# Second gate/up projections, groups 1 to 10, computed as seven block products in place of eight

## The chip, the cores and the metric

The kernel runs on one core of one Trainium2 chip. Its metric is the device time of one execution in microseconds (us), the median of several. The core has five engines that run side by side and meet only at semaphores: TensorE (PE; its weight loads are listed apart as PEld), VectorE (DVE), ScalarE (ACT), GpSimd (POOL) and SyncE (SP, which here only issues DMAs). Operands lie in SBUF; TensorE writes to eight PSUM banks of 128 x 512 float32.

## What is computed

Two transformer blocks follow one another on 512 tokens of width 1024, in float32. Only the feed-forward part of the second block is changed:

```python
D_FF_2 = 2816                                    # 22 tiles of 128
hf = rms_norm_2(x, norm_ffn_g)                   # 512 x 1024
x = x + (silu(hf @ w_ffn_gate) * (hf @ w_ffn_up)) @ w_ffn_down
```

`w_ffn_gate` and `w_ffn_up` are 1024 x 2816 each. A group is 256 columns of the gate and the same 256 of the up matrix, so there are 11 groups.

## The kernel before

**Products in three passes.** Every float32 operand is split into a high part (rounded to TensorE's fp32r format) and a rest, and each 128x128 by 128x512 product is made as three matmuls: rest x high, high x rest, high x high (`tile_products`, L1693). A weight tile goes through a fixed line of work. SyncE loads 128 rows x 512 columns into one of 4 raw slots (`load`, L638), ScalarE copies it, rounded, to one of 8 slots of `w_hi` (`hi`, L897), GpSimd subtracts to get the rest in `w_lo` (`lo`, L688), and TensorE uses it; the raw slot is free after GpSimd, the split slot after TensorE. The activations are split once per norm: h_hi by ScalarE (L986), h_lo by VectorE (L1507).

**The order of the work.** A list (`SCHEDULE`) is walked by every engine, each taking its own part of each step; within an engine the order is fixed, so an instruction that waits holds up all that stand behind it on its engine. For the second gate/up projections (phase `up2`) there is the step `("up", "up2")`: 11 groups of 8 k steps, a k step being four output tiles (two of the gate, two of the up part) of 128 x 512 in four banks. Even and odd groups take banks 0 to 3 and 4 to 7. The norm's factor rstd is not yet known when group 0 begins; it is put on the products afterwards: VectorE multiplies each bank by rstd (L1281), ScalarE takes silu of the gate tiles (L863), VectorE multiplies by the up tiles (L1301), ScalarE and VectorE split the result into g_hi (L868) and g_lo (L1309), which `down2` reads. rstd itself comes out of the last residual additions, a mean square on TensorE after k step 4 of group 0 (L1651, L1652), and Ln and Exp on ScalarE (L952, L954). The split weights run up to eight k steps ahead of TensorE, one group.

**Around it.** `residual("out2", 3)` comes before (it also fills the eight slots of group 0 of `up2`), `residual("down2", 4)` after.

## Time and profile before

| | |
|---|---|
| median of 3 runs | 1570.14 us (1569.69 to 1572.4) |
| span of the profiled execution | 1569.2 us |
| TensorE busy | 1559.0 us, 99% |
| TensorE weight loads busy | 1258.1 us, 80% |
| VectorE busy | 643.8 us, 41% |
| ScalarE busy | 692.7 us, 44% |
| GpSimd busy | 754.0 us, 48% |

The runs are timed without the profiler; the profile is one more execution, and 0.94 us lie between its span and the median of the runs. "Busy" for TensorE counts from the start of a matmul to its modelled end, and the next one starts before that, so the pace of a stream of matmuls is read from their starts.

### The profile page before, as it was taken

The numbers are of one execution on the slowest core, as the hardware profiler recorded it, in microseconds if no ns is written. First come the engines' busy times: TensorE is split into PE (matmuls) and PEld (weight loads), VectorE is DVE, ScalarE is ACT, GpSimd is POOL, SyncE is SP. The second block draws the span as 40 slices with busy tenths as digits, with TensorE's granted clock in tenths as the row PEclk, the third lists the DMA queues.
The fourth block names the chain that finished last, engine by engine and source line by source line (L and its number), as shares of the span: only waits on it lengthen the run. The fifth ranks groups of instructions, "written<-read, shape, count | busy, mean of one in ns | idle before, by whom it ended". The sixth has DMA issues, their size and how long they took to land.

```text
span 1569.2 us, 23311 instructions
## 1 busy us (share of the span) xinstructions
PE 1559.0 (99%) x8022; PEld 1258.1 (80%) x8022; DVE 643.8 (41%) x1081; ACT 692.7 (44%) x1194; POOL 754.0 (48%) x577
## 2 busy tenths in 40 slices
PE   8999999999999999999999999999999999999999
PEld 7877777888888888888877887778888888888887
DVE  5344465244355444220488544542442222210234
ACT  5565445334544444332543644754353333322342
POOL 6632475543644454444487433334544444444441
...
DMA packets 103352, 145.60 MB, mean 93 GB/s; under 512 B 11109, under 2 KB 57166, under 8 KB 103134
## 3 DMA queue, kind: packets, MB, share of 16 engines
...
## 4 chain that ended last, share of the span: by engine, by line
PE 97%; DVE 1%; DMA 0%; issue 0%; ACT 0%; SPq 0%; DVEq 0%; ACTq 0%
PE bank L1693 88%; PE bank L1601 2%; PE bank L1630 2%; PE bank L1618 2%; PE bank L1848 1%; DMA xtok<-in_x 0%; PE bank L1679 0%; DVE h_lo L1443 0%; PE bank L1871 0%; PE bank L1888 0%; PE bank L1748 0%; PE bank L1824 0%; PE bank L1882 0%; PE bank L1909 0%; PE bank L1825 0%
## 5 line engine op out<-in xcount | busy, mean ns | idle before, releaser
L688 POOL TENSOR_TENSOR w_lo<-w_raw,w_hi 128x512 fp32r<-128x512 f32 x516 | 697.6, 1361 | 784.8 <-ACT w_hi L897 784.2
L897 ACT ACTIVATE w_hi<-w_raw 128x512 fp32r<-128x512 f32 x516 | 320.0, 630 | 660.8 <-PE bank L1693 590.7
L1693 PE MATMUL bank<-h_hi,w_lo 128*128 128x512 f32 x1244 | 489.0, 393 | 1.5 <-DVE hgate L1159 1.4
L1693 PE MATMUL bank<-h_hi,w_hi 128*128 128x512 f32 x1244 | 484.4, 389 | 0.0
L1693 PE MATMUL bank<-h_lo,w_hi 128*128 128x512 f32 x1244 | 484.2, 389 | 0.0
L1693 PEld LDWEIGHTS bank<-h_hi,w_lo 128*128 128x128 f32 x1244 | 233.6, 188 | 52.8 <-issue 2.6
L1693 PEld LDWEIGHTS bank<-h_hi,w_hi 128*128 128x128 f32 x1244 | 233.5, 188 | 49.3
L1693 PEld LDWEIGHTS bank<-h_lo,w_hi 128*128 128x128 f32 x1244 | 233.7, 188 | 47.1
L1281 DVE TENSOR_TENSOR bank<-bank,rstd 128x512 f32<-128x512 f32 x88 | 60.1, 700 | 261.4 <-PE bank L1693 261.4
L1693 PE MATMUL bank<-g_hi,w_lo 128*128 128x512 f32 x352 | 137.0, 389 | 0.0
L1693 PE MATMUL bank<-g_hi,w_hi 128*128 128x512 f32 x352 | 136.9, 389 | 0.0
L1693 PE MATMUL bank<-g_lo,w_hi 128*128 128x512 f32 x352 | 136.9, 389 | 0.0
L1182 DVE TENSOR_TENSOR xT<-bank,xT 128x512 f32<-128x512 f32 x32 | 22.1, 689 | 205.7 <-PE bank L1693 203.4
L1693 PEld LDWEIGHTS bank<-g_hi,w_lo 128*128 128x128 f32 x352 | 66.1, 188 | 13.8
L1693 PEld LDWEIGHTS bank<-g_lo,w_hi 128*128 128x128 f32 x352 | 66.1, 188 | 13.7
L1693 PEld LDWEIGHTS bank<-g_hi,w_hi 128*128 128x128 f32 x352 | 66.1, 188 | 13.6
L1693 PE MATMUL bank<-w_lo,h_hi 128*128 128x512 f32 x184 | 73.5, 399 | 0.4 <-DVE fk L1156 0.4
L1693 PE MATMUL bank<-w_hi,h_hi 128*128 128x512 f32 x184 | 71.8, 390 | 0.0
L1693 PE MATMUL bank<-w_hi,h_lo 128*128 128x512 f32 x184 | 71.7, 390 | 0.0
L1290 DVE SCALAR_TENSOR_TENSOR acc<-bank,vec,acc 128x511 f32<-128x511 f32 x88 | 62.9, 746 | 13.3 <-ACT acc L852 8.1
L813 ACT ACTIVATE work<-work,mneg 128x128 f32<-128x128 f32 (+2 forms) x64 | 35.9, 561 | 37.7 <-DVEq L1264 36.9
L1693 PE MATMUL bank<-mix_hi,w_lo 128*128 128x512 f32 x128 | 49.8, 389 | 0.0
...
## 6 DMA issues: line engine op xcount, KB each, us to landing
w_raw<-in_w_in SPq DMA_DIRECT2D x168, 256.0 KB
...
```

Of the source, the lines that this page charges most:

```text
L688: e.tensor_tensor(w_lo[:, pos % SPLIT_SLOTS, :], w_raw[:, pos % RAW_SLOTS, :], w_hi[:, pos % SPLIT_SLOTS, :].bitcast(F32), ALU.subtract).t ...
L813: ins = e.activation(ring, ring, ACT.Exp, scale=-1.0, bias=mneg[:, k, j:j + 1], accum_out=rsum[:, k, j:j + 1])
L897: e.activation(w_hi[:, pos % SPLIT_SLOTS, :], w_raw[:, r, :], ACT.Copy).then_inc(hi_full, 1)
L1182: e.tensor_tensor(xT[:, j, :], bank, xT[:, j, :], ALU.add).then_inc(x_ready, 1)
L1281: e.tensor_tensor(ps[banks + n][:, :], ps[banks + n][:, :], rstd[:, :], ALU.mult).then_inc(q["scaled"], 1)
L1290: e.scalar_tensor_tensor(out=o, in0=ps[banks + n][:, 0:S - shift], scalar=vec[:, conv_col(tap, col, n // 2)], in1=o, op0=ALU.mult, op1=ALU ...
L1601: mm = e.matmul(banks[h][:, at:at + n], qk1[qn][r, pair, qb * P:n], qk1[kn][r, pair, 0:n], start=True, stop=True)
L1618: mm = e.matmul(bank[64 * h:64 * h + 64, c * P:S], vtok[vn][:, c, d], probs_t[kind][:, h, c, c * P:S], start=c == 0, stop=c == TB - 1, ski ...
L1630: mm = e.transpose(bank[:, o:o + P], work[(2 * j + h) % 4][:, c * P:(c + 1) * P], ident[:, :])
L1693: mm = e.matmul(ps[banks + n][:, :], l, r, start=k == 0 and i == 0, stop=k == p.kc - 1 and i == 2)
L1848: mm = e.matmul(o, k_[:, h, k0:k0 + 32], q, start=True, stop=True, skip_group_check=True)
```

## The change

Group 0 of `up2` stays as it was, but is now alone in its phase. For groups 1 to 10 the step `("seven", "up2")` is added. The product of a pair of 128-row blocks of the weights (columns: gate 256, up 256) with the matching pair of blocks of the activations (tokens: two halves of 256) is a 2x2 block product; it is made by Strassen's scheme in Winograd's form with seven products of half-size blocks in place of eight. Names, as in the diff:

- A *stage* j is one pair of k blocks of one group: 4 stages to a group, 40 in all (`STAGES`). A stage has seven products of 2 column tiles x 3 matmuls of 128x128 by 128x256, 42 matmuls, in the order M1, M2, M6, M7, M4, M5, M3. They add up over the group's four stages in seven banks (M1 in 4, M2 in 5, M6 in 6, M7 in 0, M4 in 1, M5 in 2, M3 in 3). All groups use these same seven banks.
- Of a stage's weights four raw blocks are loaded (each 128 x 256, its own DMA) and four block sums made of them (`weight_sums`, three VectorE instructions, into `wsum`). Three raw blocks and the four sums are split: high parts on ScalarE (`weights_hi` 128x768, `sums_hi` 128x1024), the rests of the raw blocks on VectorE (`weights_lo`, 128x768), those of the sums on GpSimd (`rests_sums`, 128x1024). Stages alternate between two halves of `w_hi` and `w_lo`, and `stage_free` waits until TensorE has used the stage two before.
- The activations are now multiplied by gain and rstd first (`normed`), and four block sums of each pair of k blocks are made (`quarter_sums`: two of the four on GpSimd, two on VectorE) and split (`quarters_hi`, `rests_a`, `rests_b`), once, beside group 0 and the first stages.
- After a group's last stage ScalarE copies M1 out (`first_product`), VectorE makes the outputs from the seven banks (`combine`, seven instructions), ScalarE takes silu, VectorE the product of gate and up, ScalarE g_hi (`g_parts`) and GpSimd g_lo (`rests_g`, 128x1024).
- The mean square moves from k step 4 to k step 1 of group 0, and the load of `ptok` from behind `up2` to the second half of `down2`. After the last stage the first eight slots of `down2` are split by lines of their own at the end of `seven_act` and `seven_pool`.

Here `halves`, `stage_slots`, `raw_stage` and `xa` only give views of buffers (two token halves; the half of `w_hi`/`w_lo` and of `w_raw` that a stage has; the k pair's four blocks in `h_hi`/`h_lo`), `seven_wait` waits for a semaphore's count, `stage_used` for TensorE's end of a stage, and `seven_free` (left out) for the copy or the combine that has read a bank.

```diff
-    ("up2", 8, 11), ("down2", 22, 2), ("pproj", 2, 2), ("pgate", 8, 2))]
+    ("up2", 8, 1), ("down2", 22, 2), ("pproj", 2, 2), ("pgate", 8, 2))]
...
+WIDE = 11
+DEEP = DC // 2
+HALF = S // 2
+STAGES = (WIDE - 1) * DEEP
+PRODUCTS = (("M1", ("A", 0), 1, 4), ("M2", ("A", 1), 2, 5), ("M6", ("B", 0), 6, 6), ("M7", ("B", 1), 5, 0),
+            ("M4", ("A", 2), 7, 1), ("M5", ("A", 3), 4, 2), ("M3", ("B", 2), 3, 3))
+COMBINED = {"M2": 2, "M6": 1, "M7": 3, "M4": 4, "M5": 6, "M3": 7}
...
+    s.append(("seven", "up2"))
...
+        def stage_free(e, j):
+            if j < 2:
+                slots_used(e, "up2", 0, (3, 7)[j])
+            else:
+                stage_used(e, j - 2)
...
+            def load_stage(j):
+                if j < 2:
+                    e.wait_ge(hi_full, PH["up2"].slot0 + (6, 8)[j])
+                    e.wait_ge(lo_full, PH["up2"].slot0 + (6, 8)[j])
+                else:
+                    seven_wait(e, "wr_hi", j - 1)
+                    seven_wait(e, "wr_lo", j - 1)
+                    seven_wait(e, "wsum", 3 * (j - 1))
+                g, q = 1 + j // DEEP, j % DEEP
+                raw = raw_stage(j)
+                for i, (name, k) in enumerate((("up", 0), ("gate", 0), ("gate", 1), ("up", 1))):
+                    r = slice((2 * q + k) * P, (2 * q + k + 1) * P)
+                    e.dma_start(raw[:, i, :], a[f"w_ffn_{name}_2"][0][r, g * HALF:(g + 1) * HALF]).then_inc(sv[f"raw{j % 2}"], 16)
...
+        def quarter_sums(e, q, link, done):
+            t = quarters[q % 2]
+            a21, a11, a12, a22, s1, s2, s3, s4 = (t[:, i, :] for i in range(8))
+            seven_wait(e, "hn", 2 * q + 2)
+            e.tensor_tensor(s3, a11, a21, ALU.subtract)
+            link(e.tensor_tensor(s1, a21, a22, ALU.add))
+            link(e.tensor_tensor(s2, s1, a11, ALU.subtract))
+            e.tensor_tensor(s4, a12, s2, ALU.subtract).then_inc(done, 1)
+        def seven_pool(e, lo):
...
+            def rests_b(q):
+                seven_wait(e, "x_hi", 2 * q + 2)
+                e.tensor_tensor(xb_lo[q][:, :, :], quarters[q % 2][:, 5:8, :], xb_hi[q][:, :, :].bitcast(F32),
+                                ALU.subtract).then_inc(sv["xb_lo"], 1)
+            def rests_sums(j):
+                seven_wait(e, "ws_hi", j + 1)
+                e.tensor_tensor(stage_slots(w_lo, j)[:, 4:8, :], wsum[j % 2][:, :, :],
+                                stage_slots(w_hi, j)[:, 4:8, :].bitcast(F32), ALU.subtract).then_inc(sv["ws_lo"], 1)
+            def rests_g(g):
+                e.wait_ge(up_sem["hi"], UP1["hi"] + 2 * g + 2)
+                e.tensor_tensor(g_lo[:, 2 * g:2 * g + 2, :], acc[:, 0:2, :], g_hi[:, 2 * g:2 * g + 2, :].bitcast(F32),
+                                ALU.subtract).then_inc(up_sem["lo"], 2)
+            quarter_sums(e, 0, link, sv["sum_pool"])
+            rests_b(0)
+            rests_sums(0)
+            quarter_sums(e, 1, link, sv["sum_pool"])
+            rests_b(1)
+            rests_b(2)
+            rests_sums(1)
+            rests_b(3)
+            for j in range(STAGES):
+                if 1 <= j < STAGES - 1:
+                    rests_sums(j + 1)
+                if j % DEEP == 0 and j:
+                    rests_g(j // DEEP)
+            ahead = PH["down2"].slot0
+            for k in range(4):
+                lo(ahead + k, ahead + k)
+            rests_g(WIDE - 1)
+            for k in range(4, SPLIT_SLOTS):
+                lo(ahead + k, ahead + k)
+        pool_links = [0]
...
+        def seven_act(e, hi, sum_first, root, uses):
+            def quarters_hi(q):
+                seven_wait(e, *(("sum_pool", q + 1) if q < 2 else ("sum_dve", q - 1)))
+                slots_used(e, "up2", 0, 2 * q + 1)
+                t = quarters[q % 2]
+                e.activation(xa(h_hi, q), t[:, 1:5, :], ACT.Copy).then_inc(sv["x_hi"], 1)
+                e.activation(xb_hi[q][:, :, :], t[:, 5:8, :], ACT.Copy).then_inc(sv["x_hi"], 1)
+            def weights_hi(j):
+                stage_landed(e, j)
+                stage_free(e, j)
+                e.activation(stage_slots(w_hi, j)[:, 1:4, :], raw_stage(j)[:, 1:4, :], ACT.Copy).then_inc(sv["wr_hi"], 1)
+            def sums_hi(j):
+                seven_wait(e, "wsum", 3 * (j + 1))
+                e.activation(stage_slots(w_hi, j)[:, 4:8, :], wsum[j % 2][:, :, :], ACT.Copy).then_inc(sv["ws_hi"], 1)
+            def first_product(g):
+                seven_wait(e, "done", 7 * (g - 1) + 1)
+                e.wait_ge(up_sem["lo"], UP1["lo"] + 2 * g)
+                e.activation(acc[:, 0:2, 0:HALF], halves(ps[4][:, :]), ACT.Copy).then_inc(sv["m1"], 1)
+            def silu(g):
+                seven_wait(e, "comb", 7 * (g - 1) + 4)
+                e.activation(acc[:, 0:2, :], acc[:, 0:2, :], ACT.Silu).then_inc(up_sem["silu"], 1)
+            def g_parts(g):
+                e.wait_ge(up_sem["prod"], UP1["prod"] + g + 2)
+                e.activation(g_hi[:, 2 * g:2 * g + 2, :], acc[:, 0:2, :], ACT.Copy).then_inc(up_sem["hi"], 2)
+            sum_first(BEHIND["up2"])
+            root(BEHIND["up2"])
+            uses("silu")
+            quarters_hi(0)
+            weights_hi(0)
+            sums_hi(0)
+            quarters_hi(1)
+            quarters_hi(2)
+            for n in range(2):
+                e.wait_ge(up_sem["scaled"], UP1["scaled"] + n + 1)
+                e.activation(acc[:, n, :], ps[n][:, :], ACT.Silu).then_inc(taken["a"], 1)
+            weights_hi(1)
+            sums_hi(1)
+            for n in range(2):
+                e.wait_ge(up_sem["prod"], UP1["prod"] + n + 1)
+                e.activation(g_hi[:, n, :], acc[:, n, :], ACT.Copy).then_inc(up_sem["hi"], 1)
+            quarters_hi(3)
+            for j in range(STAGES):
+                if 1 <= j < STAGES - 1:
+                    weights_hi(j + 1)
+                if j % DEEP == 0 and j:
+                    silu(j // DEEP)
+                if 1 <= j < STAGES - 1:
+                    sums_hi(j + 1)
+                if j % DEEP == 0 and j:
+                    g_parts(j // DEEP)
+                if j % DEEP == DEEP - 1:
+                    first_product(1 + j // DEEP)
+            ahead = PH["down2"].slot0
+            stage_used(e, STAGES - 2)
+            for k in range(4):
+                hi(ahead + k, ahead + k)
+            silu(WIDE - 1)
+            stage_used(e, STAGES - 1)
+            for k in range(4, 6):
+                hi(ahead + k, ahead + k)
+            g_parts(WIDE - 1)
+            for k in range(6, SPLIT_SLOTS):
+                hi(ahead + k, ahead + k)
...
+        def seven_dve(e, sum_rest, link):
+            def normed(q):
+                t = quarters[q % 2]
+                if q >= 2:
+                    seven_wait(e, "x_hi", 2 * q - 2)
+                    seven_wait(e, "xa_lo", q - 1)
+                    seven_wait(e, "xb_lo", q - 1)
+                for i, o in enumerate((t[:, 1::-1, :], t[:, 2:4, :])):
+                    c = 2 * q + i
+                    gain = 8 * BEHIND["up2"] + c
+                    e.scalar_tensor_tensor(out=o, in0=halves(xT[:, c, :]), scalar=vec[:, gain:gain + 1], in1=halves(rstd[:, :]),
+                                           op0=ALU.mult, op1=ALU.mult).then_inc(sv["hn"], 1)
+            def rests_a(q):
+                seven_wait(e, "x_hi", 2 * q + 1)
+                e.tensor_tensor(xa(h_lo, q), quarters[q % 2][:, 1:5, :], xa(h_hi, q).bitcast(F32), ALU.subtract).then_inc(sv["xa_lo"], 1)
+            def weight_sums(j):
+                stage_landed(e, j)
+                if j >= 2:
+                    seven_wait(e, "ws_lo", j - 1)
+                raw, t = raw_stage(j), wsum[j % 2]
+                e.tensor_tensor(t[:, 0:2, :], raw[:, 0:4:3, :], raw[:, 1::-1, :], ALU.subtract).then_inc(sv["wsum"], 1)
+                seven_wait(e, "wsum", 3 * j + 1)
+                e.tensor_tensor(t[:, 2, :], raw[:, 3, :], t[:, 0, :], ALU.subtract).then_inc(sv["wsum"], 1)
+                seven_wait(e, "wsum", 3 * j + 2)
+                e.tensor_tensor(t[:, 3, :], t[:, 2, :], raw[:, 2, :], ALU.subtract).then_inc(sv["wsum"], 1)
+            def weights_lo(j):
+                seven_wait(e, "wr_hi", j + 1)
+                e.tensor_tensor(stage_slots(w_lo, j)[:, 1:4, :], raw_stage(j)[:, 1:4, :],
+                                stage_slots(w_hi, j)[:, 1:4, :].bitcast(F32), ALU.subtract).then_inc(sv["wr_lo"], 1)
+            def combine(g, at, o, first, bank, op, product):
+                seven_wait(e, "done", 7 * (g - 1) + product)
+                e.tensor_tensor(o, first, halves(ps[bank][:, :]), op).then_inc(sv["comb"], 1)
+                seven_wait(e, "comb", 7 * (g - 1) + at)
+            def product(g):
+                e.wait_ge(up_sem["silu"], UP1["silu"] + g)
+                e.tensor_tensor(acc[:, 0:2, :], acc[:, 0:2, :], acc[:, 2:4, :], ALU.mult).then_inc(up_sem["prod"], 1)
+            sum_rest(BEHIND["up2"])
+            e.wait_ge(rstd_ready, BEHIND["up2"] + 1)
+            normed(0)
+            weight_sums(0)
+            rests_a(0)
+            normed(1)
+            weights_lo(0)
+            weight_sums(1)
+            rests_a(1)
+            normed(2)
+            quarter_sums(e, 2, link, sv["sum_dve"])
+            for n in range(4):
+                tile_ready(e, "up2", 0, n)
+                e.tensor_tensor(ps[n][:, :], ps[n][:, :], rstd[:, :], ALU.mult).then_inc(up_sem["scaled"], 1)
+            for n in range(2):
+                e.wait_ge(up_sem["scaled"], UP1["scaled"] + n + 3)
+                e.wait_ge(taken["a"], taken_before("up2", 0, "a") + n + 1)
+                e.tensor_tensor(acc[:, n, :], ps[2 + n][:, :], acc[:, n, :], ALU.mult).then_inc(taken["d"], 1)
+                e.wait_ge(taken["d"], taken_before("up2", 0, "d") + n + 1)
+                e.nop().then_inc(up_sem["prod"], 1)
+            weights_lo(1)
+            weight_sums(2)
+            rests_a(2)
+            for n in range(2):
+                e.wait_ge(up_sem["hi"], UP1["hi"] + n + 1)
+                e.tensor_tensor(g_lo[:, n, :], acc[:, n, :], g_hi[:, n, :].bitcast(F32), ALU.subtract).then_inc(up_sem["lo"], 1)
+            normed(3)
+            quarter_sums(e, 3, link, sv["sum_dve"])
+            rests_a(3)
+            for j in range(STAGES):
+                if 1 <= j < STAGES - 1:
+                    weights_lo(j + 1)
+                if j % DEEP == 0 and j:
+                    product(j // DEEP)
+                if j % DEEP < DEEP - 1:
+                    if 1 <= j < STAGES - 2:
+                        weight_sums(j + 2)
+                    continue
+                g = 1 + j // DEEP
+                lower, upper = (acc[:, 2:4, c] for c in (slice(0, HALF), slice(HALF, S)))
+                gate_1, gate_2 = (acc[:, 0:2, c] for c in (slice(0, HALF), slice(HALF, S)))
+                seven_wait(e, "m1", g)
+                combine(g, 1, lower, gate_1, 6, ALU.add, 3)
+                combine(g, 2, gate_1, gate_1, 5, ALU.add, 2)
+                combine(g, 3, upper, lower, 0, ALU.add, 4)
+                if j < STAGES - 2:
+                    weight_sums(j + 2)
+                combine(g, 4, gate_2, upper, 1, ALU.subtract, 5)
+                combine(g, 5, lower, lower, 2, ALU.add, 6)
+                combine(g, 6, upper, upper, 2, ALU.add, 6)
+                combine(g, 7, lower, lower, 3, ALU.add, 7)
+            product(WIDE - 1)
...
+            def seven_products(j):
+                g, q = 1 + j // DEEP, j % DEEP
+                hi_, lo_ = stage_slots(w_hi, j), stage_slots(w_lo, j)
+                for i, (name, (part, block), w, b) in enumerate(PRODUCTS):
+                    if i == 0:
+                        seven_wait(e, "wr_lo", j + 1)
+                    if i == 2:
+                        seven_wait(e, "ws_lo", j + 1)
+                    if g == 1 and i in (0, 2):
+                        seven_wait(e, "xa_lo" if i == 0 else "xb_lo", q + 1)
+                    if q == 0:
+                        if g > 1:
+                            seven_free(e, b, g - 1)
+                        elif b >= 4:
+                            e.wait_ge(bank_free[b], USE[("up2", b)][1])
+                        else:
+                            tile_taken(e, "up2", 0, b)
+                    x_hi, x_lo = ((xa(h_hi, q), xa(h_lo, q)) if part == "A" else (xb_hi[q], xb_lo[q]))
+                    x_hi, x_lo = x_hi[:, block, :], x_lo[:, block, :]
+                    for n in range(2):
+                        c, o = slice(n * P, (n + 1) * P), ps[b][:, n * HALF:(n + 1) * HALF]
+                        e.matmul(o, lo_[:, w, c], x_hi, start=q == 0 and n == 0, stop=False, skip_group_check=True)
+                        e.matmul(o, hi_[:, w, c], x_lo, start=False, stop=False, skip_group_check=True)
+                        mm = e.matmul(o, hi_[:, w, c], x_hi, start=False, stop=q == DEEP - 1, skip_group_check=True)
+                    if q == DEEP - 1:
+                        mm.then_inc(sv["done"], 1)
+                    elif i == len(PRODUCTS) - 1:
+                        mm.then_inc(sv["used"], 1)
...
+                elif x == ("up", "up2"):
+                    for k in range(DC):
+                        slot("up2", 0, k, 0, lambda n: tile_taken(e, *previous_group("up2", 0), n))
+                        if k == 1:
+                            mean_square(BEHIND["up2"])
+                elif what == "seven":
+                    for j in range(STAGES):
+                        seven_products(j)
```

## Rows read from the trace of the kernel before

**Rows 1.** Page, parts 1 and 4: engines' busy time, and the chain of waits.
```profile
PE 1559.0 (99%) x8022; PEld 1258.1 (80%) x8022; DVE 643.8 (41%) x1081; ACT 692.7 (44%) x1194; POOL 754.0 (48%) x577
...
PE 97%; DVE 1%; DMA 0%; issue 0%; ACT 0%; SPq 0%; DVEq 0%; ACTq 0%
```

**Rows 2.** Windows: busy us (instructions) of each engine, PE clock, DMA share, GB/s.
```profile
8.00:11.40 3.40, 3.40 (x18) 3.40 (x18) 0.00 (x0) 2.56 (x5) 0.00 (x0) 0.50 0.91 351
...
1145.10:1166.90 21.80, 21.80 (x98) 18.04 (x97) 6.96 (x9) 11.99 (x18) 14.94 (x11) 1.00 0.41 121
1166.90:1384.50 217.60, 217.60 (x962) 180.18 (x961) 54.47 (x81) 73.46 (x121) 104.18 (x80) 1.00 0.33 99
```

**Rows 3.** Timeline, TensorE (start us, length us): up2 starts, its pace, down2 starts.
```profile
1145.12 0.39 PE L1693 MATMUL bank<-h_hi,w_lo 128*128 128x512 f32 x1
...
1199.97 0.39 PE L1693 MATMUL bank<-h_hi,w_lo 128*128 128x512 f32 x1
...
1203.82 0.39 PE L1693 MATMUL bank<-h_hi,w_hi 128*128 128x512 f32 x1
...
1384.93 0.39 PE L1693 MATMUL bank<-g_hi,w_lo 128*128 128x512 f32 x1
```

**Rows 4.** Timeline, TensorE near the end: matmuls with 256 columns (L1679).
```profile
1553.62 0.28 PE L1679 MATMUL bank<-w_lo,h_hi 128*128 128x256 f32 x1
...
1554.34 0.40 PE L1693 MATMUL bank<-w_lo,h_hi 128*128 128x512 f32 x1
```

**Rows 5.** VectorE by line and form (busy us, mean ns | idle before); one line's min/median/max.
```profile
L1281 DVE TENSOR_TENSOR bank<-bank,rstd 128x512 f32<-128x512 f32 x88 | 60.1, 700 | 261.4 <-PE bank L1693 261.4
...
L1137 DVE TENSOR_TENSOR otok<-otok,xback 128x512 f32<-128x512 f32 x7 | 4.8, 692 | 0.2
...
L1137 DVE TENSOR_TENSOR otok<-otok,xback 128x256 f32<-128x256 f32 x2 | 0.8, 424 | 0.1
...
L1342 DVE TENSOR_TENSOR hE<-hb x6: 1201/1475/3310, 794.9 to 849.6; 128x1024 f32<-128x1024 f32 x6
```

**Rows 6.** GpSimd: one line's min/median/max ns; a form's mean ns.
```profile
L751 POOL TENSOR_TENSOR hK<-hk,hE x6: 2423/3370/3916, 801.4 to 853.7; 128x1024 f32<-128x1024 f32 x6
...
L736 POOL TENSOR_TENSOR work<-work,after 128x256 f32<-128x256 f32 x8 | 6.1, 787 | 0.0
```

**Rows 7.** Timeline, VectorE and GpSimd, 808 to 814 us: two inputs in SBUF on both.
```profile
808.53 2.14 DVE L1355 TENSOR_TENSOR hQ<-hq,hE 128x1024 f32<-128x1024 f32 x1
809.54 3.39 POOL L751 TENSOR_TENSOR hK<-hk,hE 128x1024 f32<-128x1024 f32 x1
...
810.70 3.31 DVE L1342 TENSOR_TENSOR hE<-hb 128x1024 f32<-128x1024 f32 x1
```

**Rows 8.** Timeline, GpSimd and VectorE, 1135 to 1138 us: the same with 512 columns.
```profile
1135.36 1.63 POOL L688 TENSOR_TENSOR w_lo<-w_raw,w_hi 128x512 fp32r<-128x512 f32 x1 [1.33 <-ACT w_hi L897]
...
1135.77 1.77 DVE L1527 TENSOR_TENSOR work<-work,work 128x512 f32<-128x512 f32 x1
```

**Rows 9.** Timeline, both engines, 1165 us: VectorE with one input in PSUM.
```profile
1165.56 2.67 DVE L1281 TENSOR_TENSOR bank<-bank,rstd 128x512 f32<-128x512 f32 x4 [8.94 <-PE bank L1693]
1165.58 1.30 POOL L688 TENSOR_TENSOR w_lo<-w_raw,w_hi 128x512 fp32r<-128x512 f32 x1 [1.42 <-ACT w_hi L897]
```

**Rows 10.** ScalarE by line and form: copies of 512 and 1024 columns, from SBUF and PSUM.
```profile
L897 ACT ACTIVATE w_hi<-w_raw 128x512 fp32r<-128x512 f32 x516 | 320.0, 630 | 660.8 <-PE bank L1693 590.7 <-DMA w_raw<-in_w_ffn_up 42.3 <-DMA w_raw<-in_w_in 20.8
...
L904 ACT ACT_TABLE_LOAD x16 | 20.5, 1283 | 1.1 <-PEq L1925 0.8
...
L863 ACT ACTIVATE acc<-bank 128x512 f32<-128x512 f32 x22 | 11.8, 587 | 0.0
...
L929 ACT ACTIVATE x_squares<-xtok 128x1024 f32<-128x1024 f32 x4 | 4.2, 1057 | 4.7 <-DMA xtok<-in_x 4.5
```

**Rows 11.** Timeline, 1147 to 1153 us: last square added, GpSimd's rests, a load and its landing.
```profile
1147.53 2.40 DVE L1527 TENSOR_TENSOR work<-work,work 128x512 f32<-128x512 f32 x2
1147.95 4.37 POOL L688 TENSOR_TENSOR w_lo<-w_raw,w_hi 128x512 fp32r<-128x512 f32 x3 [10.96 <-ACT w_hi L897]
...
1150.02 0.38 SPq L638 DMA_DIRECT2D w_raw<-in_w_ffn_up  x1
...
1152.15 0.63 ACT L897 ACTIVATE w_hi<-w_raw 128x512 fp32r<-128x512 f32 x1 [1.41 <-DMA w_raw<-in_w_ffn_up]
```

88 lines of the change are left out of this document (73 added, 15 removed).

## The prediction

> **What bounds the kernel now.** I read the page's busy times and the chain of waits first: TensorE is busy 99% of the span and 97% of the chain is its own; no other engine reaches 50% [rows 1]. The stretch that the change touches, groups 1 to 10 of `up2`, shows the same in the windows: 217.6 us, TensorE without a gap, VectorE at work for 54, ScalarE for 73, GpSimd for 104 [rows 2]. So TensorE's pace is the price of everything before, and its columns are what the change cuts. The starts on the timeline give that pace: 3.85 us for 17 steps, 0.2265 us for a matmul with 512 columns [rows 3]; near the end six matmuls with 256 columns take 0.72 us, 0.120 us each, which is more than half of 0.2265 [rows 4]. The phase runs from 1145.12 to 1384.93 us [rows 3].
>
> **TensorE's part.** A group had 8 x 4 x 3 = 96 matmuls, 21.75 us. It gets 4 stages of 42 with 256 columns, 168 x 0.120 = 20.16 us (5.04 a stage, 0.72 a product). An eighth of the columns goes, but 72 more matmuls come: 1.6 us a group, 16 us in ten, is all that there is to gain, if TensorE still never waits.
>
> By the Trainium skill (TensorE: Matmul & The Clock Gate, Back-to-back issue gap) 256 and 512 columns cost 262 and 518 cycles, 109 and 216 ns at 2.4 GHz; by that the gain would be an estimated 24 us. The trace has 120 and 226 ns [rows 3, 4], and the measurement decides.
>
> **The others' part of a group.** Durations: VectorE needs 0.69 us for 512 columns, 0.42 for 256, 1.20 to 1.24 for 1024 [rows 5], so about 0.95 for 768 (between its neighbours), and 0.03 us more where it waits for its own last result [rows 5]. GpSimd needs 2.42 us for 1024 columns alone and 0.79 for 256 [rows 6]. ScalarE needs 0.63 for 512, 1.06 for 1024, 0.59 from PSUM [rows 10], so about 0.85 for 768. A group gives ScalarE 4 x (0.85 + 1.06) + 0.59 + 2 x 1.06 = 10.4 us; GpSimd five operations of 1024 columns (four `rests_sums`, one `rests_g`), 12.1; VectorE 4 x 1.6 (`weight_sums`) + 4 x 0.95 (`weights_lo`) + 1.2 (`product`) + 7 x 0.73 (`combine`) = 16.5. Each alone is below 20.16.
>
> They are not alone. Where VectorE and GpSimd both read two operands from SBUF, the timeline shows one waiting for the other's end. VectorE's operation of 808.53 ends at 810.67; GpSimd's, issued at 809.54, ends at 812.93, 2.26 after that; VectorE's next, issued at 810.70, ends at 814.01, 1.08 after GpSimd's, having taken 3.31 for 1.2 us of work [rows 7]. They take turns, and a turn costs about 0.14 less than the operation alone. With 512 columns the same: VectorE ends 0.55 after GpSimd [rows 8]. With one operand in PSUM VectorE isn't held: four of 0.67 beside a rest on GpSimd [rows 9]. Before, there was little of this in `up2`, since what VectorE did there took mostly PSUM operands. Now `weight_sums`, `weights_lo` and `product` have both operands in SBUF, and so has every GpSimd operation. Only the seven combines, which read PSUM, can lie beside GpSimd.
>
> The Trainium skill (SBUF — State Buffer, Who interferes with whom) says that whoever holds the shared port pair keeps it for the whole instruction and the other blocks fully. The trace bears out the turns, but not their full price: by full durations (2.42 and 1.22 in place of 2.26 and 1.08) a group would be an estimated 1.2 us longer than below, some 11 us in all.
>
> **The period of a group.** I lay VectorE's order out from one `product`'s end (0), with n2, n3, n4 the group's later stages and n5, n6 the next group's first two. `weight_sums(n3)` to 1.6; GpSimd takes `rests_g` then (g_hi is ready at 1.1), to 3.9; `weights_lo(n3)` 4.7; GpSimd `rests_sums(n3)` 7.0; `weight_sums(n4)` 8.4; `weights_lo(n4)` 9.4; first third of `weight_sums(n5)` 10.2; GpSimd `rests_sums(n4)` 12.4; the other thirds 13.2; `weights_lo(n5)` 14.1; wait for ScalarE, which has to round the sums of n5 before it copies M1 out (13.2 + 1.06 + 0.59), 14.9; GpSimd's `rests_sums(n5)` lies under the three combines to 17.1; `weight_sums(n6)` 18.7; four combines 21.65; `weights_lo(n6)` 22.6. Silu had to wait for the fourth combine (19.5), the sums of n6 are rounded behind it on ScalarE (21.6), so GpSimd's `rests_sums(n6)` ends at 24.9; `product` 26.0. That is VectorE's own 16.2 (turns shorten it a little), four of GpSimd's five turns at 2.26, and 0.8 for M1. TensorE waits in three places of it: for `weights_lo` of n6 and n3, and in a stage for the rests of sums. Only two stages' weights are held, so it cannot run ahead.
>
> So I take 26.0 us for a group against 21.75. Below it is bounded by 21.5 (two of the four turns fall under combines) and by TensorE's own 20.16; above by 28.3 (the fifth turn is paid for too).
>
> **The start.** Group 0 begins at 1145.12 as before. The last square is added at 1149.93 and GpSimd is in its rests to about 1154 [rows 11]; VectorE's sum_lo takes its turn, 1151.65, so the mean square, now behind k step 1 (1150.56), holds TensorE for 1.1 us, and with its own 0.45 group 0 ends at 1168.5. rstd: two matmuls, then Ln and Exp of 0.6 each [rows 10], 1153.65. Loads land some 2 us after issue [rows 11] and are in time here and later. Everything of q = 0 is done before 1168, and stage 0 runs at once, to 1173.5. But the second quarter's sums wait for `normed(1)` (four operations of 0.79 on GpSimd, one behind the other), which takes turns with `rests_b(0)` and `rests_sums(0)`: GpSimd has them at 1171.6, ScalarE splits them to 1173.6, and VectorE goes through `rests_a(1)` (1174.0), `normed(2)` (1177.05), its own four sums (1178.9), the four scalings (1181.7) and two products (1183.3) of group 0 before `weights_lo(1)`, 1184.4. TensorE waits 10.9 us for stage 1. Next VectorE has `weight_sums(2)`, `rests_a(2)`, g_lo, `normed(3)` and its sums (1194.05); ScalarE must split these (1196.0) before `weights_hi(2)`; `weights_lo(2)` ends at 1199.0. TensorE waits 8.7 us for stage 2 and 0.9 inside it. Stage 3 begins at 1204.9, against 1183.6 with no wait. Without taking turns the same order gives 1196.4; these are the bounds.
>
> **The end.** After the tenth group's last stage TensorE goes on with `down2`; its first four slots are split under that stage (4 x 0.63 on ScalarE, 4 x 1.3 on GpSimd), the rest by two us before they are due, and g_lo of the last group comes 45 us before it is read. I cost it at nothing; uncovered it is some 3 us. The `ptok` load has moved past twelve and more k steps of weights that are loaded ahead: nothing. The table loads of ScalarE (1.28 us each [rows 10]) lie in waits for rstd and for the sums: nothing.
>
> **Sum.** Start of the first group's last stage 1204.9; nine periods of 26.0, 1438.9; its last stage 5.3, 1444.2, where `down2` began at 1384.93: +59.3. On the span of 1569.2 that is 1628.5; 0.94 us lie outside of it in the median; and the waits of 8 to 11 us can cost TensorE some clock: it had 0.50 in an early stretch after it had been idle and 1.00 since [rows 2]. I take 0.6 us for this (bounds 0 and 4: two stretches of that length at half pace). 1630.
>
> **Rivals.** (1) GpSimd's turns hardly hold VectorE, as they fall under combines or in its waits. Layout without turns: start 1196.4, period 21.45 (still set by silu, rounding, GpSimd in a row behind the fourth combine), end of phase 1394.6: 1580. For it: GpSimd stands idle for half of the time. Against it: rows 7 and 8, and that each rest is released just when VectorE is in the next weights. 0.12.
> (2) TensorE's pace decides: all else is hidden, from the point where a stage's weights are ready within its predecessor's 5.04 us. 1168.5 + 201.6 = 1370.1, 14.8 below before: 1555, the one case that is faster. For it: each engine's sum is below 20.16. Against it: stages 1 and 2, whose chain passes through group 0's end on VectorE; they alone give back the 16 us. Start and groups would both have to be off. 0.06; half-way to it (start late, groups at 20.2) gives 1383 + 184.7 of rest, 1569, no change: 0.03.
> (3) The clock falls in each group's waits (2 us and 1 us). If TensorE ran half of a group at the low level of 1.2 GHz, it would need 30.2 us for it and set the pace: 9 x 4.2 more, 1668. Against it: it works 20 of 26 us. 0.07.
> The forecast keeps 0.72.
>
> **Range and chances.** From the bounds of the period (9 x -4.5, 9 x +2.3) and of the start (-8.5, +4) the forecast reaches from 1585 to 1655, and this leaves out most of the rivals: 1585 to 1655. A difference under 0.2%, 3 us, can't be told from none. Faster 0.06, same 0.03, slower 0.91.
>
> **What would show it.** Right: VectorE's SBUF operations and GpSimd's rests lengthened to 2 to 3.5 us in `up2`, in turns; starts of matmuls 0.120 us apart within a stage; TensorE idle twice for 8 to 11 us just after group 0, then some 6 us in each group, released by `weights_lo` and `rests_sums`; M1 of one group to the next 26 us apart. Wrong: `weights_lo` of 0.95 us throughout, periods below 22 us, or no wait of TensorE after group 0.

## The result, and the profile after

The changed kernel takes 1620.12 us, the median of four runs (1619.54 to 1620.26); the kernel before took 1569.91 beside it (1569.55 to 1572.4). The ratio is 1.0318, 95% interval 1.0303 to 1.0332: slower by 50 us. The forecast was 1630, in a range of 1585 to 1655. The profiled execution has a span of 1617.8 us, against 1569.2.

Parts 1 and 4 of the page of the changed kernel, to be laid beside [rows 1]:

```profile
PE 1563.2 (97%) x8742; PEld 1290.3 (80%) x8742; DVE 843.2 (52%) x1261; ACT 721.9 (45%) x1190; POOL 791.7 (49%) x559
...
PE 82%; DVE 10%; issue 4%; ACT 1%; POOL 1%; DMA 0%; SPq 0%; DVEq 0%; ACTq 0%; POOLq 0%
```

VectorE has 199 us more, and a tenth of the chain of waits, in which it had 1%. TensorE's busy time did not fall, although it has an eighth fewer columns in ten groups: a matmul counts for as long as it takes, and part of these ran at the low clock (0.213 us from start to start, rows below, in place of 0.120). So the windows are the better view. Columns: length, then busy us and instructions of PE, PEld, DVE, ACT and POOL, the granted clock, DMA share, GB/s. The first is group 0, the second the start (first stage to the start of the first group's last stage), the third nearly all the rest [rows 2]; the fourth row is one period of 25.20 us:

```profile
1145.10:1167.50 22.40, 21.37 (x94) 17.38 (x93) 16.26 (x15) 11.10 (x15) 16.63 (x12) 1.00 0.17 50
1167.50:1202.80 35.30, 19.41 (x127) 18.98 (x126) 31.44 (x36) 12.53 (x16) 16.22 (x9) 0.76 0.18 54
1202.80:1429.10 226.30, 198.29 (x1519) 190.27 (x1518) 209.50 (x215) 88.98 (x99) 115.44 (x46) 0.97 0.28 84
...
1341.20:1366.40 25.20, 21.58 (x168) 20.47 (x168) 23.54 (x25) 9.90 (x11) 12.87 (x5) 1.00 0.29 85
```

VectorE, at work for a quarter of groups 1 to 10 before [rows 2], is now busy for 209.5 of 226.3 us: it is what everything waits for. The timeline shows that this is no full load of its own. One period on VectorE, and GpSimd beside it (start us, length us; in brackets idle before and its releaser):

```profile
1331.52 2.13 DVE L1575 TENSOR_TENSOR acc<-acc,bank 128x512 f32<-128x512 f32 x3 [0.74 <-ACT acc L1040]
...
1335.22 2.84 DVE L1575 TENSOR_TENSOR acc<-acc,bank 128x512 f32<-128x512 f32 x4
1338.09 3.10 DVE L1569 TENSOR_TENSOR w_lo<-w_raw,w_hi 128x768 fp32r<-128x768 f32 x1
1341.11 1.21 DVE L1581 TENSOR_TENSOR acc<-acc 128x1024 f32<-128x1024 f32 x1
...
1344.25 2.68 DVE L1569 TENSOR_TENSOR w_lo<-w_raw,w_hi 128x768 fp32r<-128x768 f32 x1 [0.40 <-ACT w_hi L1029]
1346.85 2.87 DVE L1560 TENSOR_TENSOR wsum<-w_raw 128x512 f32<-128x512 f32 x1
...
1350.56 0.95 DVE L1569 TENSOR_TENSOR w_lo<-w_raw,w_hi 128x768 fp32r<-128x768 f32 x1
1351.42 0.69 DVE L1560 TENSOR_TENSOR wsum<-w_raw 128x512 f32<-128x512 f32 x1
1352.14 2.51 DVE L1562 TENSOR_TENSOR wsum<-w_raw,wsum 128x256 f32<-128x256 f32 x1
```

```profile
1331.09 2.41 POOL L786 TENSOR_TENSOR w_lo<-wsum,w_hi 128x1024 fp32r<-128x1024 f32 x1 [1.92 <-ACT w_hi L1034]
1338.02 2.36 POOL L786 TENSOR_TENSOR w_lo<-wsum,w_hi 128x1024 fp32r<-128x1024 f32 x1 [4.52 <-ACT w_hi L1034]
1343.62 2.49 POOL L792 TENSOR_TENSOR g_lo<-acc,g_hi 128x1024 fp32r<-128x1024 f32 x1 [3.24 <-ACT g_hi L1050]
1346.07 3.10 POOL L786 TENSOR_TENSOR w_lo<-wsum,w_hi 128x1024 fp32r<-128x1024 f32 x1
1351.81 2.56 POOL L786 TENSOR_TENSOR w_lo<-wsum,w_hi 128x1024 fp32r<-128x1024 f32 x1 [2.64 <-ACT w_hi L1034]
```

The rest of weights takes 0.95 us alone (1350.56) and 3.10 where GpSimd had begun just before it (1338.02 against 1338.09). Four of GpSimd's five operations hold VectorE so: 3.10 for 0.95, 2.68 for 0.95, 2.87 for 0.69, 2.51 for 0.42, together 8.15 us. The fifth (1331.09) lies beside the combines, whose three take 2.13 as if alone. Without these 8.15 VectorE's work is 15.9 us a period, under TensorE's 20.16. So VectorE and GpSimd meet not only at semaphores, as the first section has it, but at SBUF too.

TensorE's waits from group 0's end to the last group's (who waited for whom: us in total, times, longest), and the two long ones in the start on the timeline, with two matmuls at the low clock behind the first:

```profile
PE bank L2095 <- DVE w_lo L1569: 28.3, 15, 6.7
PE bank L2095 <- ACT acc L1062: 9.1, 1, 9.1
PE bank L2095 <- DVE acc L1575: 3.7, 8, 0.5
PE bank L2095 <- POOL w_lo L786: 2.7, 5, 0.5
```

```profile
1178.97 0.58 PE L2095 MATMUL bank<-xb_hi,w_lo 128*128 128x256 f32 x1 [9.14 <-ACT acc L1062]
...
1179.57 0.41 PE L2097 MATMUL bank<-xb_hi,w_hi 128*128 128x256 f32 x1
1179.78 0.41 PE L2095 MATMUL bank<-xb_hi,w_lo 128*128 128x256 f32 x1
...
1195.71 0.58 PE L2095 MATMUL bank<-h_hi,w_lo 128*128 128x256 f32 x1 [6.75 <-DVE w_lo L1569]
...
1433.56 0.40 PE L2027 MATMUL bank<-g_hi,w_lo 128*128 128x512 f32 x1
```

`down2` starts at 1433.56, against 1384.93 [rows 3]: 48.6 us later, which is the whole difference of the spans. It adds up: group 0 ends 0.6 later; 35.3 us of start for 15.1 of work is 20.2; nine periods and a last stage, 1202.8 to 1433.6, are 44.3 over what TensorE needs for them (9 x 20.16 + 5.04); and the columns give back 16.4 (218.0 us of ten groups before, 201.6 now). The waits listed make up 28 of the 44.3; the rest is matmuls at the low clock and gaps too short for the list. After `down2`'s start nothing differs: 184.27 us to the span's end before, 184.25 now.

### The profile page after: what moved, and what is told of

Its sections match the earlier page's. It is cut to its first block, busy times and chain, and to the rows that moved or that the text cites. A ratio compares the mean times of both kernels' runs of the same rounds, so it can differ in the third digit from the quotient of the medians.

```text
span 1617.8 us, 24144 instructions
## 1 busy us (share of the span) xinstructions
PE 1563.2 (97%) x8742; PEld 1290.3 (80%) x8742; DVE 843.2 (52%) x1261; ACT 721.9 (45%) x1190; POOL 791.7 (49%) x559
## 3 DMA queue, kind: packets, MB, share of 16 engines
HBM read 142.24 MB, written 2.13 MB: 89 GB/s over the span
## 4 chain that ended last, share of the span: by engine, by line
PE 82%; DVE 10%; issue 4%; ACT 1%; POOL 1%; DMA 0%; SPq 0%; DVEq 0%; ACTq 0%; POOLq 0%
PE bank L2027 71%; DVE acc L1575 3%; PE bank L1935 2%; PE bank L1964 2%; DVE wsum L1560 2%; PE bank L1952 2%; DVE wsum L1562 1%; PE bank L2095 1%; PE bank L2096 1%; PE bank L2097 1%; DVE w_lo L1569 1%; DVE quarters L1546 1%; DVE acc L1581 1%; DMA xtok<-in_x 0%; PE bank L2224 0%
## 5 line engine op out<-in xcount | busy, mean ns | idle before, releaser
L830 POOL TENSOR_TENSOR w_lo<-w_raw,w_hi 128x512 fp32r<-128x512 f32 x436 | 590.1, 1365 | 658.9 <-ACT w_hi L1117 657.0
L2027 PE MATMUL bank<-h_hi,w_lo 128*128 128x512 f32 x924 | 364.6, 395 | 1.6 <-DVE hgate L1381 1.3
L2027 PE MATMUL bank<-h_hi,w_hi 128*128 128x512 f32 x924 | 360.0, 390 | 0.0
L2027 PE MATMUL bank<-h_lo,w_hi 128*128 128x512 f32 x924 | 359.7, 389 | 0.0
L2027 PEld LDWEIGHTS bank<-h_hi,w_hi 128*128 128x128 f32 x924 | 173.4, 188 | 36.9
L786 POOL TENSOR_TENSOR w_lo<-wsum,w_hi 128x1024 fp32r<-128x1024 f32 x40 | 105.2, 2630 | 85.1 <-ACT w_hi L1034 85.1
L2095 PE MATMUL bank<-h_hi,w_lo 128*128 128x256 f32 x320 | 95.8, 300 | 32.0 <-DVE w_lo L1569 28.3
L2097 PE MATMUL bank<-h_hi,w_hi 128*128 128x256 f32 x320 | 92.7, 290 | 0.0
L2096 PE MATMUL bank<-h_lo,w_hi 128*128 128x256 f32 x320 | 92.6, 289 | 0.0
L2095 PE MATMUL bank<-xb_hi,w_lo 128*128 128x256 f32 x240 | 72.1, 300 | 11.9 <-ACT acc L1062 9.1
```

The costliest lines, as they stand in the source:

```text
L786: e.tensor_tensor(stage_slots(w_lo, j)[:, 4:8, :], wsum[j % 2][:, :, :], stage_slots(w_hi, j)[:, 4:8, :].bitcast(F32), ALU.subtract).then_ ...
L830: e.tensor_tensor(w_lo[:, pos % SPLIT_SLOTS, :], w_raw[:, pos % RAW_SLOTS, :], w_hi[:, pos % SPLIT_SLOTS, :].bitcast(F32), ALU.subtract).t ...
L2027: mm = e.matmul(ps[banks + n][:, :], l, r, start=k == 0 and i == 0, stop=k == p.kc - 1 and i == 2)
L2095: e.matmul(o, lo_[:, w, c], x_hi, start=q == 0 and n == 0, stop=False, skip_group_check=True)
L2096: e.matmul(o, hi_[:, w, c], x_lo, start=False, stop=False, skip_group_check=True)
L2097: mm = e.matmul(o, hi_[:, w, c], x_hi, start=False, stop=q == DEEP - 1, skip_group_check=True)
```

## The experiments

Theory A: VectorE and GpSimd take turns wherever both read SBUF, and these turns are the loss in the groups. Theory D: the start is long because VectorE has too much work ahead of each of the first stages. Each expectation names their rivals. "Period" is from the start of one group's last stage to the next one's, "start" from the first stage to the first group's last one; the kernel before took 1569.17 us beside the first four experiments, 1569.57 beside the next three, 1570.35 and 1569.61 beside the two last pairs.

**GpSimd only writes.** The rests of sums become three fills of about the same total length:

```diff
-                e.tensor_tensor(stage_slots(w_lo, j)[:, 4:8, :], wsum[j % 2][:, :, :],
-                                stage_slots(w_hi, j)[:, 4:8, :].bitcast(F32), ALU.subtract).then_inc(sv["ws_lo"], 1)
+                t = stage_slots(w_lo, j)[:, 4:8, :].bitcast(F32)
+                link(e.memset(t, 0.0))
+                link(e.memset(t, 0.0))
+                e.memset(t[:, 0:2, :], 0.0).then_inc(sv["ws_lo"], 1)
```

> The rests of the block sums are left out: GpSimd fills their place with three memsets of about the same length together (some 2.5 us a stage), which write but read nothing from SBUF. Theory A (the period of 25.2 us comes from VectorE and GpSimd taking turns wherever both read two SBUF operands): VectorE's operations go back to 0.42 to 1.2 us, the period falls to 21 to 21.5 us, the first group's last stage starts some 5 us sooner, the time is 1575 to 1588. Theory B (what counts is that GpSimd's 2.4 us lie on the path from the rounded sums to TensorE, whoever reads what): nothing changes, 1618 to 1622.

1581.82 us, ratio 1.0078 [1.0061, 1.0095]; period 21.27 in place of 25.2. The timeline, VectorE and then GpSimd:

```profile
1338.57 0.96 DVE L1571 TENSOR_TENSOR w_lo<-w_raw,w_hi 128x768 fp32r<-128x768 f32 x1
1339.44 1.22 DVE L1583 TENSOR_TENSOR acc<-acc 128x1024 f32<-128x1024 f32 x1
...
1342.58 2.68 DVE L1571 TENSOR_TENSOR w_lo<-w_raw,w_hi 128x768 fp32r<-128x768 f32 x1 [0.40 <-ACT w_hi L1031]
```

```profile
1338.47 0.96 POOL L787 MEMSET w_lo<- 128x1024 f32 x1 [4.39 <-ACT w_hi L1036]
1339.49 0.96 POOL L788 MEMSET w_lo<- 128x1024 f32 x1
...
1341.96 2.49 POOL L794 TENSOR_TENSOR g_lo<-acc,g_hi 128x1024 fp32r<-128x1024 f32 x1 [0.93 <-ACT g_hi L1052]
```

GpSimd is as busy as before, at the same place, and VectorE's rest of weights takes 0.96 where it took 3.10. So it is not GpSimd's lateness: it is that both read. The one operation of a group in which GpSimd still reads, `rests_g` (1341.96), still holds VectorE: 2.68 for 0.95. By the Trainium skill (SBUF — State Buffer, Who interferes with whom) a VectorE instruction with two SBUF inputs contends with a GpSimd instruction that reads SBUF and not with one that only writes it; these rows agree. One part of the expectation failed: the first group's last stage starts 1.5 us sooner (1201.3), not 5, since the start is 3.6 us shorter but begins 2.1 later.

**No rests of sums.** The same instruction over one column in 256 (`[:, 4:8, 0:1]` and `[:, :, 0:1]`).

> GpSimd's rests of the block sums are cut to one column in 256, so its turns and its time on the path both go; VectorE, ScalarE and TensorE do all that they did. Theory A (turns): the period falls to 20.2 to 21 us, near TensorE's own 20.16, and the time to 1565 to 1578: even so no clear gain over the kernel before (1570), since the start still costs 10 to 15 us. Theory C (VectorE's own chained work sets the period): it stays near 25 us, 1615 to 1620.

1581.19 us, 1.0079 [1.0062, 1.0095]; period 21.04, start 31.1. This agrees with A on what is lost, but both lie above the expectation. One turn is left, that of `rests_g`: it lengthens a rest of weights to 2.68 us here too, and TensorE waits up to 0.5 us a group for it. I had taken it to be gone with the others. The start keeps 16 us of waits (6.8 for group 0's banks, 3.7 for `weights_lo`, and matmuls at the low clock), and that is theory D's matter.

**The rests of sums on VectorE.** `rests_sums` moves from GpSimd's list to VectorE's, each behind `weights_lo` of its stage:

```diff
-                    rests_sums(j + 1)          # GpSimd, each stage
...
                     weights_lo(j + 1)
+                    rests_sums(j + 1)          # VectorE, each stage
```

> The rests of the block sums move from GpSimd to VectorE, which does them in 1.2 us; GpSimd keeps the rests of g and of the activations' sums. VectorE gets 4.8 us more work a group. Theory A (turns): three of the four turns at 2.26 go, VectorE's own work rises from 16.2 to 21, one turn and the wait for M1 stay: period about 23, the time 1595 to 1605, faster than with GpSimd's help. Theory C (VectorE's own work, chained, sets the period and GpSimd relieves it): 4.8 us more in each of nine periods, some 1660.

1601.17 us, 1.0204 [1.0187, 1.0221]; period 23.2. VectorE has 4 x 1.2 us more work in a group, and the run is some 18 us shorter by the ratios: the operation costs VectorE 1.2 us where GpSimd's turn cost it 2.1 to 2.2. The one row still lengthened is the one beside `rests_g`, which GpSimd kept:

```profile
1332.47 2.68 DVE L1558 TENSOR_TENSOR w_lo<-w_raw,w_hi 128x768 fp32r<-128x768 f32 x1 [0.40 <-ACT w_hi L1018]
1335.07 1.21 DVE L1564 TENSOR_TENSOR w_lo<-wsum,w_hi 128x1024 fp32r<-128x1024 f32 x1
```

**GpSimd only under the combines.** From the last one: GpSimd takes the rests of sums of each group's first stage, which fall beside the combines, and gives `rests_g` to VectorE:

```diff
+            for g in range(1, WIDE - 1):
+                rests_sums(e, DEEP * g)        # GpSimd
-                rests_g(g)
...
+                    if (j + 1) % DEEP:
+                        rests_sums(e, j + 1)   # VectorE
```

> Taken from the kernel with all sums' rests on VectorE (1601): GpSimd gets back only the rests of each group's first stage, which are due while VectorE combines from PSUM, and gives the rests of g to VectorE. Theory A (turns): one rest of 1.2 us goes under the combines and the last turn of 2.26 becomes 1.2 of VectorE's own; the period falls from 23.2 to 20.9 to 21.5, the start stays, 1581 to 1587. Theory F (the chain of silu, rounding and rests behind the fourth combine sets the period, whichever engine makes the rests): 23 us stay, 1598 to 1603.

1585.23 us, 1.0098 [1.0082, 1.0113], as A had it; period 21.48. The one operation a group that GpSimd keeps (2.41 us at 1332.07) is of the same kind as in the changed kernel, but it lies beside the combines, and three of these take 2.13 us together, as they do there. With the three experiments before it this settles the groups' part.

**The start in another order.** `normed(2)` and its sums go behind `weights_lo(1)` and `weight_sums(2)`, so that group 0's scalings and the first stages' weights come earlier:

```diff
-            normed(2)
-            quarter_sums(e, 2, link, sv["sum_dve"])
...
             weights_lo(1)
             weight_sums(2)
-            rests_a(2)
+            normed(2)
+            quarter_sums(e, 2, link, sv["sum_dve"])
...
+            rests_a(2)                         # behind g_lo
```

> Only the order at the start changes: group 0's scalings, silu and products and the second stage's weights go ahead of the third quarter of the activations on VectorE, ScalarE and GpSimd. Theory D (the start costs what VectorE has to do up to the fourth quarter's rests, in any order): the wait inside stage 0 goes and a later one grows, the first group's last stage starts at 1202 to 1205 as in the changed kernel (1202.8), the time is 1618 to 1622. Theory E (the order holds TensorE up: banks 0 to 3 stay taken by group 0): that stage starts some 9 us sooner, 1611.

1621.17 us, 1.0330 [1.0313, 1.0348]: no gain, start 35.3 us as before. The waits in this start and the next stages:

```profile
PE bank L2095 <- DVE w_lo L1569: 12.0, 2, 11.0
PE bank L2095 <- ACT acc L1061: 3.5, 1, 3.5
```

The 9.1 us for group 0's banks fell to 3.5, and the 6.7 for the weights of stage 2 rose to 11.0. What counts is the sum of VectorE's work: in either order all of it, the fourth quarter too, stands ahead of stage 2's weights.

**No rests of the activations' raw blocks** (`rests_a` over one column in 256).

> The changed kernel with the rests of the activations' raw blocks cut to one column in 256: four instructions of 1.2 us less on VectorE, all at the start. Theory D (the start costs what VectorE has to do there): from the first stage's start to the start of the group's last stage 30 to 31 us in place of 35.3, the period stays at 25.2, 1614 to 1616. Theory E (TensorE is held by the order, by ScalarE's splits or by GpSimd, not by VectorE's load): 35 us, 1619 to 1621.

1617.03 us, 1.0303 [1.0287, 1.0318]; start 31.6 in place of 35.3. Four operations of 1.2 us and their turns bring 3.7 us of the start. This is D's direction, but start and time lie 0.6 and 1 us above its bands, and the two kernels' intervals (1.0287 to 1.0318, 1.0303 to 1.0332) overlap: the gain in time is at the edge of what can be told.

**The whole start on VectorE.** From the version with GpSimd under the combines: all `quarter_sums` and `rests_b` on VectorE as well, so that GpSimd does nothing in the start; and group 0's scalings go ahead of the third quarter.

> On top of the kernel that uses GpSimd under the combines only: at the start too VectorE makes all block sums and rests of the activations (4.7 us more work for it, some 9 us of turns less), and group 0's scalings and silu go before the third quarter. Theory A with D: from the first stage's start to the start of the group's last stage 28 to 31 us in place of some 34, period 21, the time 1577 to 1582; still not below the kernel before, as the start alone costs 13 us or more over TensorE's own 15.1 and the period gives back at most 0.8 us in each of nine groups. If GpSimd's help outweighs its turns at the start, it is slower than the kernel with GpSimd under the combines only.

1579.92 us, 1.0064 [1.005, 1.0077]; start 27.9 against 33.1 of the version that it was made from. Its window over the start:

```profile
1153.60:1195.00 41.40, 32.10 (x182) 28.79 (x181) 40.06 (x63) 17.52 (x21) 0.13 (x1) 0.88 0.22 65
```

VectorE is busy for 40.06 of 41.4 us and GpSimd for 0.13: the start is now VectorE's volume alone. It is 5 us shorter although VectorE has more instructions. The move off GpSimd and the new order came together here and were not run apart; on the changed kernel a new order alone gained nothing.

**The second stage's weights on GpSimd, and in the next one the start in order of need.** In the first, GpSimd gets one more operation a group under the combines, and ScalarE copies M1 out before it rounds the next sums:

```diff
             for g in range(1, WIDE - 1):
                 rests_sums(e, DEEP * g)
+                weights_lo(e, DEEP * g + 1)
...
+                if j % DEEP == DEEP - 1:
+                    first_product(1 + j // DEEP)
                 if 1 <= j < STAGES - 1:
                     sums_hi(j + 1)
-                if j % DEEP == DEEP - 1:
-                    first_product(1 + j // DEEP)
```

> From the version with the whole start on VectorE (period 21.47 us, start 27.9 us from stage 0 to the first group's last stage). Two moves in the groups: the rests of the raw weights of each group's second stage go from VectorE to GpSimd, where they lie beside the later combines, which read PSUM; and ScalarE copies M1 out before it rounds the next sums. Theory A (VectorE's own work and the turns set the period): VectorE has some 1 us less and one wait of some 0.8 us less, so that TensorE's own 20.16 us comes close: period 20.2 to 20.5 us, start unchanged, 9 x 1.0 to 1.2 us less: 1568 to 1571 us. Theory G (the chain of hand-overs from the sums over their rounding to their rests sets the period, and GpSimd has now one operation more in it): period 21.4 to 22.5 us, 1579 to 1589 us.

1572.07 us, 1.0012 [1.0003, 1.0021]. Eight periods are 20.36 to 20.43, as A expected; one is 22.23, and the time lies 1 us above A's band. Which of the two moves brought how much was not run apart. The second puts `normed(3)` and its sums behind the rests of stage 2's weights, g_lo of group 0 later, and `rests_b(1)` on GpSimd:

```diff
-            normed(3)
-            quarter_sums(e, 3, link, sv["sum_dve"])
...
             for j in range(STAGES):
                 if 1 <= j < STAGES - 1:
                     weights_lo(e, j + 1)
...
+                if j == 1:
+                    normed(3)
+                    quarter_sums(e, 3, link, sv["sum_dve"])
```

> The version with the second stage's weights on GpSimd, and the start put in the order in which TensorE needs it: the rests of the third stage's weights ahead of the normed rows and sums of the fourth quarter, the rests of group 0's product later, the rests of the second quarter's sums of activations on GpSimd beside the scalings. Theory D (the start is VectorE's volume ahead of each stage): the start falls from 27.9 to 22 to 24 us against 15.1 without a wait, 4 to 6 us less than the version before it: 1562 to 1567 us, which is below the kernel before. Theory E (the start is set by when its inputs come, whatever the order): start 27 to 28 us, the same time as the version before it within 2 us.

1575.39 us, 1.0029 [1.0017, 1.0042]: slower than the one before it, against both theories. The start did fall, to 24.4 us (22 to 24 expected). But the profile has four long periods (24.58 for the first, three of 22.2) where the other has one. Timeline of a normal period and of the long one, both of the first of the two kernels, VectorE and then GpSimd:

```profile
1242.24 0.69 DVE L1560 TENSOR_TENSOR wsum<-w_raw 128x512 f32<-128x512 f32 x1
...
1243.42 0.42 DVE L1564 TENSOR_TENSOR wsum<-wsum,w_raw 128x256 f32<-128x256 f32 x1
...
1262.32 1.27 DVE L1560 TENSOR_TENSOR wsum<-w_raw 128x512 f32<-128x512 f32 x1
...
1264.08 2.00 DVE L1564 TENSOR_TENSOR wsum<-wsum,w_raw 128x256 f32<-128x256 f32 x1
```

```profile
1239.91 2.42 POOL L774 TENSOR_TENSOR w_lo<-wsum,w_hi 128x1024 fp32r<-128x1024 f32 x1 [14.78 <-ACT w_hi L1034]
1243.51 2.05 POOL L794 TENSOR_TENSOR w_lo<-w_raw,w_hi 128x768 fp32r<-128x768 f32 x1 [1.18 <-ACT w_hi L1029]
...
1260.63 2.41 POOL L774 TENSOR_TENSOR w_lo<-wsum,w_hi 128x1024 fp32r<-128x1024 f32 x1 [15.07 <-ACT w_hi L1034]
1263.95 1.85 POOL L794 TENSOR_TENSOR w_lo<-w_raw,w_hi 128x768 fp32r<-128x768 f32 x1 [0.91 <-ACT w_hi L1029]
```

Normally GpSimd's first operation ends at 1242.33, just as VectorE comes to the weight sums, and its second is issued at 1243.51, behind VectorE's last third. In the long period GpSimd ends at 1263.04, 0.7 us after VectorE came; the sums are late, and the second operation, issued at 1263.95, is 0.13 ahead of the last third, which takes 2.00 for 0.42. VectorE comes 1.69 us behind GpSimd's issue in place of 2.33: counted from its weight sums before (1237.02 and 1257.45), GpSimd is 0.29 later, behind a later rounding on ScalarE, and VectorE 0.35 sooner, having no wait for TensorE ahead of its combines (0.58 in the normal period). This shift of 0.6 us costs 1.9.

**The order of that turn fixed, and the fourth quarter's weights earlier.** One wait is added, and in the second kernel the stage 3 weights move up:

```diff
                 rests_sums(e, DEEP * g)
+                seven_wait(e, "wsum", 3 * (DEEP * g + 2))
                 weights_lo(e, DEEP * g + 1)
...
                     quarter_sums(e, 3, link, sv["sum_dve"])
+                    weight_sums(3)             # second kernel only
                     rests_a(3)
+                    weights_lo(e, 3)           # second kernel only
                     rests_b(e, 3)
```

> From the version with the start in order of need, whose groups take either 20.36 or 22.23 us: in the long ones GpSimd's rest of sums ended 0.7 us after VectorE had come to the next weight sums, and GpSimd's second operation then came between VectorE's thirds (1.27 and 2.00 us in place of 0.69 and 0.42). One wait is added: GpSimd begins the second stage's weights only behind VectorE's sums of that stage. Theory A (who comes first decides the length of a group, the work being the same): the second collision is gone, long groups cost 0 to 0.7 us in place of 1.87; the version before it had four of them in its profile: 4.7 to 7.5 us less, 1568 to 1571 us. Theory H (the long groups come from something else that the turns only show, such as a late ScalarE): long groups of about 22.2 us stay, 1574 to 1577 us.

> The same added wait, and in the start the weight sums and the rests of weights of the fourth stage are moved ahead into VectorE's 1.1 us wait for the fourth quarter's rounding; ScalarE rounds these weights before that quarter. Theory D (volume and order ahead of each stage): stage 3 begins 1.3 to 2 us earlier, and TensorE's last wait before it falls from 4.8 to about 3 us; the version with the added wait alone, less 1.3 to 2 us, and less about 2.3 us more if the clock does not fall in stage 3 after the shorter wait: 1565 to 1569 us, below the kernel before. Theory E (inputs set the start): the same as the version with the added wait alone within 0.7 us.

The added wait alone: 1570.26 us, 1.0003 [0.9994, 1.0012], by the ratios some 4 us less than without it, for making GpSimd wait; the longest period but the first is 20.63. The first stays long in both kernels (23.07 and 23.58 us); no run was made to find out why. With the earlier weights: 1568.08 us, 0.9990 [0.9981, 0.9999], start 22.3. The place of the long period in the first of the two, VectorE and then GpSimd:

```profile
1262.58 1.26 DVE L1565 TENSOR_TENSOR wsum<-w_raw 128x512 f32<-128x512 f32 x1
...
1264.33 0.43 DVE L1569 TENSOR_TENSOR wsum<-wsum,w_raw 128x256 f32<-128x256 f32 x1
```

```profile
1264.84 1.85 POOL L796 TENSOR_TENSOR w_lo<-w_raw,w_hi 128x768 fp32r<-128x768 f32 x1 [1.55 <-DVE wsum L1569]
```

VectorE comes as soon behind GpSimd's issue as before (1.69 us), pays 0.57 for that operation, and the second stays behind its sums. What TensorE still waits for in the last kernel:

```profile
PE bank L2110 <- DVE acc L1603: 3.1, 1, 3.1
PE bank L2110 <- DVE w_lo L796: 2.0, 1, 2.0
PE bank L2110 <- DVE acc L1574: 1.4, 4, 0.5
```

This is the best version here, 1.5 us (0.1%) below the kernel before. By the bound of 0.2% that the prediction set it can't be told from it, though the interval just excludes 1.

## Why the prediction was right, and where it was off

**What bounds, and TensorE's part: right.** Stages without a wait take 5.04 us, 20.16 a group, as counted. `down2` and all behind it cost nothing.

**Taking turns: right, and shown.** With GpSimd's reads gone (written over, cut to a column, moved to VectorE, or laid under the combines) the period falls from 25.2 to between 21.0 and 23.2 us, in line with A each time, though the kernel with one column in 256 lies above A's band in its period (21.04) and its time.

**The period: 26.0 forecast, 25.2 measured.** The term that was mis-sized is the turn: four at 2.26, 9.0, of which 8.15 was paid. I took each as if VectorE arrived just when GpSimd began; the one at 1344.25 came 0.6 later and paid 1.73, and the other three paid 2.09 to 2.18. VectorE's own work was 15.9 for 16.2, and its waits 1.1 (0.74 for M1, 0.40 for ScalarE's rounding) for 0.8. The count of turns, four of five with the fifth under the combines, held. The nine periods took 225.7 us for 234 forecast (the first was 24.0), which is 8.3 of the 10 by which the forecast was too high.

**The start: right in sum, wrong in place, and in part by luck.** It ends at 1202.8 (forecast 1204.9), with 20.2 us lost. The forecast lost 21.3 (1204.9 against 1183.6), though the three waits that it names come to 20.5. But "stage 0 runs at once" failed. Its fourth product, M7, writes bank 0, which group 0 holds until its scaling and silu are done; TensorE waited 9.1 us there and none ahead of stage 1. I had all the times for this (the four scalings before silu are in the sum), but followed only the weights and activations of a stage, and not the bank that it writes. The sum came out mostly since the same VectorE list stands behind both waits, as the reordered start shows: it moved the waits and left their total. The rest is luck: stage 2 came 28.2 us after stage 0 for 30.5 forecast, and then took 7.1 us, part of it at the low clock, for 5.9 forecast. The second wait was 6.7 us, outside the 8 to 11 named as a sign.

**The clock: rival (3) fell.** Its premise happened in part: the granted clock fell to 0.50 in four of the nine periods, for 3.4 us each, and for 10.2 and 6.8 us in the start. At 0.50 matmuls are 0.213 us apart for 0.120, less than the double that the rival took. The periods with a fall took 25.19 to 25.23 us, those without 25.19 to 25.27 but for the first (24.0): a fall cost nothing where VectorE set the pace. In the start the price is at most the 2.1 us by which stage 2 exceeds 5.04 (0.6 taken, bounds 0 and 4); stage 0 lost as much, but TensorE waited for VectorE behind it.

**The rivals with no cost of turns (1580) and with TensorE's pace (1555).** Neither happened, but the experiments built both halves: without most of the turns the groups do run in 20.4 to 21.5 us, and the two kernels whose rests of sums read nothing, or one column in 256, gave 1581 to 1582, near rival (1)'s 1580, with one turn a group left in them. The 16 us of columns is real. What takes them back in the best version: it starts stage 0 at 1168.5, 1.6 late; its start has 7.2 us of waits and low clock; nine periods are 187.5 in place of 181.4, over half of this excess in the first. That leaves 1383.4 for `down2`'s start, 1.6 ahead of 1384.93.

**The range.** The bounds that it names for period and start reach down to 1581 (1630 - 40.5 - 8.5), not 1585; nothing hangs on it here.

**Open.** Why the clock fell in four of the periods and not in the others, whose waits are the same, no run here tells. Nor was a start tried whose first stages avoid group 0's banks; the 3.1 us left there is the last wait of that kind.
